# HGRN head loop: keys as one exponential, and input weights split during the first MLP

## The edit

**Keys.** The key (1-lb)·sigmoid(-f) is exp(-nlk), with nlk = max(f,0) + ln(1+exp(-|f|)) - log(1-lb), from the logarithm that the log-sigmoid already has. So `ck` = nlk + cum, and a key times a decay is one exponential of (reference - ck). `diff` writes the left halves as reference minus ck and the right halves as cum minus reference, and only the right halves get a product (q). `kd` and `kds` use ck in place of cum, and the exponential `ekd` is the decayed key. The plain key, for the diagonal, is one exponential into `lev[:, 1]`; the diagonal product moves one tile earlier, and `left1` and `left2` wait for it. The mean goes from VectorE into the scale and bias of ScalarE's Ln.

**Weights.** The 32 blocks of "in_odd" leave the stream. During the first MLP, groups 0 to 6, SP loads them into `p_raw`, GpSimd splits them with the same two instructions, and SP writes both halves to DRAM scratch; the loop then fetches w_hi and w_lo from there. The buffers lie where x lies, so x is written to DRAM at the boundary before the MLP (`x_parked`) and fetched back before its last group (`act_x_back`). The first group takes eight blocks, two after each of its blocks 4 to 7; groups 1 to 6 take four each, one after every second block.

The diff, cut to its core (renamed counters, declarations and step lists left out):

```diff
+AHEAD = "in_odd"
+AHEAD_BLOCKS = 32
+AHEAD_AFTER = {4: 2, 5: 2, 6: 2, 7: 2}
...
         def sp_weights(sp):
-            with sp.Fori(0, BLOCKS // 2) as i:
...
+            def load(split, n, b):
+                sp.wait_ge(w_ready, split + 1)
+                sp.dma_start(w_raw[:, b, :], block(io["w"], n)).then_inc(w_loaded[b], 16)
+
+            def ahead_in(e, b):
+                sp.wait_ge(p_ready, e + 1)
+                sp.dma_start(p_raw[:, b, :], block(io["w"], e + FIRST_BLOCK[AHEAD])).then_inc(p_loaded[b], 16)
+
+            def ahead_out(e, b):
+                sp.wait_ge(p_ready, e + (1 + LOOKBACK))
+                sp.dma_start(block(io["w_hi_scratch"], e), p_hi[:, b].bitcast(F32)).then_inc(p_stored[b], 16)
+                sp.dma_start(block(io["w_lo_scratch"], e), p_lo[:, b].bitcast(F32)).then_inc(p_stored[b], 16)
...
+            for j in range(8):
+                load(n0 + j, n0 + j, j % 2)
+                for _ in range(AHEAD_AFTER.get(j, 0)):
...
+                    ahead_in(e, e % 2)
+                    if e:
+                        ahead_out(e - 1, (e - 1) % 2)
+                    e += 1
+            with sp.Fori(1, GROUPS - 1) as g:
+                for j in range(8):
+                    load(g * 8 + (n0 + j), g * 8 + (n0 + j), j % 2)
+                    if j % 2:
+                        ahead_in(g * 4 + (4 + j // 2), (j // 2) % 2)
+                        ahead_out(g * 4 + (3 + j // 2), (j // 2 + 1) % 2)
...
+                    sp.wait_ge(unit_done, i * 2 + (LOOKBACK + FIRST_UNIT[AHEAD] - 1 + b))
...
+                    for w, scratch in ((w_hi, "w_hi_scratch"), (w_lo, "w_lo_scratch")):
+                        sp.dma_start(w[:, b]..., block(io[scratch], i * 2 + b)).then_inc(w_whole[b], 16)
...
+        def pool_ahead(pool, e, b, turn):
+            pool.wait_ge(p_loaded[b], turn)
+            pool.wait_ge(p_ready, e + LOOKBACK)
...
+                pool.wait_ge(p_stored[b], turn * 2 - 32)
+            pool.tensor_tensor(p_hi[:, b], p_raw[:, b, :], ones[:, 0:1].broadcast_to([P, KC * P]), ALU.mult
+                               ).then_inc(p_hi_made, 1)
+            pool.wait_ge(p_hi_made, e + 1)
+            pool.tensor_tensor(p_lo[:, b], p_raw[:, b, :], p_hi[:, b].bitcast(F32), ALU.subtract).then_inc(p_ready, 1)
...
-        PE_ORDER = ("g0 vturn g1 g2 g3 g4 diag score1 g5 ...
+        PE_ORDER = ("g0 vturn g1 g2 g3 diag g4 score1 g5 ...
...
-                step(f"diff{l}", TT_, lev[...], whole, ref, ALU.subtract)
+                step(f"left{l}", TT_, blocks(lev[:, l % 2], l, 0, n), ref, left, ALU.subtract)
+                step(f"right{l}", TT_, blocks(lev[:, l % 2], l, 1, n), right, ref, ALU.subtract)
...
-                ha.wait(dve, "sig_f", h)
+                ha.wait(dve, "ln1", h)
+                step("soft_neg", STT, ck[:], f, 0.0, soft, ALU.max, ALU.add)
+                step("nlk", dve.tensor_scalar, ck[:], ck[:], col(log_less), None, ALU.subtract)
...
-                step("key", dve.tensor_scalar, key[:], key[:], col(one_less), None, ALU.mult)
...
+                step("ck", TT_, ck[:], ck[:], cum[:], ALU.add)
...
-                ha.wait(dve, "ekd", h)
-                step("kdec", TT_, kdec, kdec, key[:], ALU.mult)
...
-                step(f"left{l}", TT_, blocks(x_, l, 0, n), blocks(x_, l, 0, n), blocks(key[:], l, 0, n), ALU.mult)
-                step(f"right{l}", TT_, blocks(x_, l, 1, n), blocks(x_, l, 1, n), blocks(q, l, 1, n), ALU.mult)
+                step(f"score_in{l}", TT_, blocks(x_, l, 1, n), blocks(x_, l, 1, n), blocks(q, l, 1, n), ALU.mult)
...
-            hv.wait(act, "out", h - 1)
-            step("sig_f", key[:], f, ACT.Sigmoid, scale=-1.0)
...
+            hv.wait(act, "nlk", h)
+            step("key", lev[:, 1], ck[:], ACT.Exp, scale=-1.0)
...
-            hv.wait(act, "mean_o", h)
-            step("ln_o", lev[:, 1], lev[:, 1], ACT.Ln)
+            ht.wait(act, "stat_o", h)
+            step("ln_o_p", t3(lev[:, 1])[:, 0:2], ps[:, 3:5, 0:TT], ACT.Ln, scale=1.0 / P, bias=eps[:, 0:1])
+            step("ln_o", t3(lev[:, 1])[:, 2], ps[:, CHS, 0:TT], ACT.Ln, scale=1.0 / P, bias=eps[:, 0:1])
...
-            mix0.scalar(act, x_ready(2))
-            mlp0.scalar(act)
+            mix0.scalar(act, x_ready(2), on_x=lambda e, k: e.dma_start(io["x_scratch"][k], x[:, k]).then_inc(x_parked, 16))
+            mlp0.scalar(act, before_last=lambda: act_x_back(act))
```

More of the change, by code:

```diff
@@ new lines, in sp_weights @@
+            with sp.Fori(1, GROUPS - 1) as g:
[4 more added lines that the diff above has]
+                        ahead_out(g * 4 + (3 + j // 2), (j // 2 + 1) % 2)
+            ahead_out(AHEAD_BLOCKS - 1, 1)
+            for j in range(8):
+                n = (GROUPS - 1) * 8 + n0 + j
+                load(n, n, j % 2)
+            for b in range(2):
+                sp.wait_ge(p_stored[b], 16 * AHEAD_BLOCKS)
@@ new lines, in sp_weights @@
+            with sp.Fori(0, AHEAD_BLOCKS // 2) as i:
+                for b in range(2):
+                    sp.wait_ge(unit_done, i * 2 + (LOOKBACK + FIRST_UNIT[AHEAD] - 1 + b))
+                    if b == 0:
+                        sp.wait_ge(w_ready, LOOKBACK + FIRST_SPLIT[AHEAD])
+                    for w, scratch in ((w_hi, "w_hi_scratch"), (w_lo, "w_lo_scratch")):
+                        sp.dma_start(w[:, b].rearrange("p k m -> p (k m)").bitcast(F32), block(io[scratch], i * 2 + b)
+                                     ).then_inc(w_whole[b], 16)
@@ L149, in pool_split @@
+            s0, n0 = FIRST_SPLIT["out_odd"], FIRST_BLOCK["out_odd"]
+            with sp.Fori(0, (BLOCKS - n0) // 2) as i:
+                for b in range(2):
+                    load(i * 2 + (s0 + b), i * 2 + (n0 + b), b)
         def pool_split(pool, count, b, turn_of_slot, free_at):
@@ L456, in scalar @@
                         self.act.done(act.activation(h_hi[:, j], sq[:, j % 2], ACT.Copy), f"hi{j}")
+                with act.Fori(0, GROUPS - 1) as g:
+                    group(g)
+                if before_last:
+                    before_last()
+                group(GROUPS - 1)
                 for m in range(KC):
@@ L1312, in build_trunk @@
         reset_in = at("reset_in", [P, T], R1 + 33792 + 4096)
-        V = ["logsig", "gap", "query", "floor", "key", "logf", "cum", "diff1"]
+        V = ["soft_neg", "nlk", "logsig", "gap", "query", "floor", "logf", "cum", "ck", "left1", "right1"]
         for _l in LEVELS:
-            V += ([f"diff{_l + 1}"] if _l < 7 else []) + [f"left{_l}", f"right{_l}"]
+            V += ([f"left{_l + 1}", f"right{_l + 1}"] if _l < 7 else []) + [f"score_in{_l}"]
             if _l == 1:
@@ L1332, in build_trunk @@
         VEC_ORDER = ("t0 floor t1 decay t2 level1 t3 t4 level2 gates t5 level3 decays t6 level4 t7 level5 level6 t8 level7 "
-                     "last t9 states result t10 mean t11 out").split()
+                     "last t9 states result t10 t11 out").split()
         T_ = []
@@ L1409, in vturn @@
                 he.wait(pe, "t8", h)
[L1410 removed]
+                ha.wait(pe, "ln_o", h - 1)
                 turn_all(v, 3, "vturn")
             def diag():
[L1414 removed]
+                hv.wait(pe, "query", h)
+                ha.wait(pe, "key", h)
                 ha.wait(pe, "vtok_s", h)
@@ L1418, in diag @@
                     cols = slice(c * P, c * P + w)
-                    mm = pe.matmul(chunk_out(5, c, w)[0:w], key[:, cols], q[:, cols], start=True, stop=True)
+                    mm = pe.matmul(chunk_out(5, c, w)[0:w], lev[:, 1, cols], q[:, cols], start=True, stop=True)
                 ht.done(mm, "diag")
@@ L1588, in states @@
                              ps[:, 5 + c % 2, 0:P], ALU.mult, ALU.add)
-            o, m = key, lev[:, 1]
+            o, m = ck, lev[:, 1]
             def result():
@@ L1611, in out @@
                      o[:], gnorm[:, 0:1], g, ALU.mult, ALU.mult)
-            pieces = dict(floor=floor, decay=decay, gates=gates, decays=decays, last=last_, states=states, result=result, mean=mean, out=out)
+            pieces = dict(floor=floor, decay=decay, gates=gates, decays=decays, last=last_, states=states, result=result, out=out)
             for l in LEVELS:
```

132 lines of the change are left out of this document (85 added, 47 removed).

## The computation

```python
log_f = logaddexp(log(max(lb, LOG_FLOOR)), log1p(-lb) + log_sigmoid(fz))
kf = (1.0 - lb) * sigmoid(-fz)
b = cumsum(log_f)                                   # in a chunk
scores = einsum('bthd,bshd,btshd->bhts', q, k, exp(b_t - b_s))   # causal
o = scores @ v + (q * exp(b)) @ S
S = exp(b_last) * S + (k * exp(b_last - b)).T @ v
o = o * rsqrt(mean(o * o) + eps) * gnorm_w * silu(g)
```

## The kernel as it stood

| | us |
|---|---|
| median of 3 runs (lowest to highest) | 3173.05 (3171.64 to 3179.79) |
| the profiled execution, in all | 3189.45 |
| its span, first to last instruction | 3187.6 |
| TensorE busy in the span | 2816.1 (88%) |
| VectorE, ScalarE, GpSimd busy | 1611.8, 548.6, 1022.0 |

### Its profile

How to read it: one execution, slowest core, us unless ns; L and a number is a source line. 1 busy time by engine, 2 the same in 40 slices (tenths; PEclk the granted TensorE clock), 3 DMA queues, 4 the chain that set the end, 5 groups by cost and what they waited for, 6 DMA issues and landing times.

```text
span 3187.6 us, 40512 instructions
## 1 busy us (share of the span) xinstructions
PE 2816.1 (88%) x16759; PEld 2660.5 (83%) x16759; DVE 1611.8 (51%) x1397; ACT 548.6 (17%) x691; POOL 1022.0 (32%) x432
## 2 busy tenths in 40 slices
PE   7959578799999999977889988886879999999995
PEld 6958458789999999976888888785869999999994
DVE  4923364463333333364777667777455323333336
ACT  3000162120000000022333332334122000000001
POOL 2313002444443344443222221120253434433444
PEclk9975568999999999988998998997989999999997
DMA  3151202101111111112111010110211111111111
GB/s 133 33 84 44 56 1 81 40 27 47 43 43 46 46 46 46 40 53 75 34 35 42 34 35 28 35 38 23 82 33 34 47 46 46 40 46 46 46 46 55
DMA packets 64817, 147.71 MB, mean 46 GB/s; under 512 B 20231, under 2 KB 31528, under 8 KB 64568
## 3 DMA queue, kind: packets, MB, share of 16 engines
q1 hardware_dynamic: 27072, 98.58, 9.4%
q10 hardware_dynamic: 37640, 47.66, 5.1%
HBM read 125.46 MB, written 20.73 MB: 46 GB/s over the span
## 4 chain that ended last, share of the span: by engine, by line
PE 69%; DVE 19%; ACT 4%; issue 4%; ACTq 2%; DMA 1%; POOL 0%; DVEq 0%; POOLq 0%
PE ps L204 47%; PE ps L1371 5%; DVE lev L1495 4%; PE ps L1429 3%; PE ps L213 3%; DVE x L315 2%; DVE raw L1495 2%; DVE h_lo L440 2%; PE ps L287 1%; PE ps L226 1%; DVE sq L1495 1%; ACT lev L1624 1%; PE ps L1469 1%; PE ps L1081 1%; DVE cum L1495 1%
## 5 line engine op out<-in xcount | busy, mean ns | idle before, releaser
L155 POOL TENSOR_TENSOR w_hi<-w_raw,ones 128x1024 fp32r<-128x1024 f32 x188 | 362.9, 1930 | 2012.8 <-PE ps L204 1151.5
L204 PE MATMUL ps<-a_hi,w_hi 128*128 128x352 f32 x2064 | 668.5, 324 | 15.0 <-DVE u_p L723 8.2
L204 PE MATMUL ps<-a_hi,w_lo 128*128 128x352 f32 x2064 | 666.0, 323 | 0.0
L204 PE MATMUL ps<-a_lo,w_hi 128*128 128x352 f32 x2064 | 663.9, 322 | 0.0
L157 POOL TENSOR_TENSOR w_lo<-w_raw,w_hi 128x1024 fp32r<-128x1024 f32 x188 | 531.8, 2829 | 14.8
L204 PEld LDWEIGHTS ps<-a_hi,w_hi 128*128 128x128 f32 x2064 | 388.5, 188 | 15.9 <-DVE u_p L723 8.5
L204 PEld LDWEIGHTS ps<-a_lo,w_hi 128*128 128x128 f32 x2064 | 391.2, 190 | 0.0
L204 PEld LDWEIGHTS ps<-a_hi,w_lo 128*128 128x128 f32 x2064 | 388.6, 188 | 0.0
L204 PE MATMUL ps<-h_hi,w_hi 128*128 128x352 f32 x1152 | 373.5, 324 | 0.1
L204 PE MATMUL ps<-h_hi,w_lo 128*128 128x352 f32 x1152 | 371.1, 322 | 0.0
L204 PE MATMUL ps<-h_lo,w_hi 128*128 128x352 f32 x1152 | 369.6, 321 | 0.0
(11 more groups left out here) (271 smaller groups left out, 4219.3 us busy)
## 6 DMA issues: line engine op xcount, KB each, us to landing
w_raw<-w SPq DMA_DIRECT2D x188, 512.0 KB, 3.6
x<-x ACTq DMA_DIRECT2D x16, 528.0 KB, 7.7
x_scratch<-x ACTq DMA_DIRECT2D x8, 528.0 KB, 2.7
x<-x_scratch ACTq DMA_DIRECT2D x8, 528.0 KB, 8.1
y<-x ACTq DMA_DIRECT2D x8, 528.0 KB, 2.7
state_s<-h_in ACTq DMA_DIRECT2D x8, 512.0 KB, 3.3
h_sample<-state_s ACTq DMA_DIRECT2D x8, 512.0 KB, 2.6
u_scratch<-u_p ACTq DMA_DIRECT2D x1, 2112.0 KB, 7.4
```

Source lines behind the costliest of these rows:

```text
L155: pool.tensor_tensor(hi, w_raw[:, b, :], ones[:, 0:1].broadcast_to([P, KC * P]), ALU.mult).then_inc(hi_made, 1)
L204: mm = pe.matmul(tiles[:, t], wt[:, b, w], at_[:, k, cols], start=(n == 0 and i == 0), stop=(n == len(ks) - 1 and i == 2))
```

## A guess before measuring

TensorE bounds the MLP; in head turns it stalls on VectorE, made late partly by GpSimd's splits. -93.0 -5 -1.9 +7 +2 +0.4 = -90.5 gives a 3082.5 us median, own range 3070 to 3096, wider range 3056 to 3112.

## On the chip

New time over old: 0.9729, so faster.

The changed kernel takes 3092.32 us in the median of four runs (3084.4 to 3095.64), the kernel before 3176.42 in four (3171.64 to 3184.75; the table ahead has the first three): a ratio of 0.9729, 95% interval 0.9698 to 0.9759. The profiled execution of it took 3095.64 us, with a span of 3093.8 against 3187.6 before, at a mean granted clock of 0.925.

A forecast was written before the change was run, and what follows sets the result against it.

The forecast's parts named there:

- The turns: Seven head turns: less VectorE work and no splits beside it shorten each from 94.1 to 80.8 us, -93.0 in all.
- The first unknown: First score of a turn: whether a 1.5 us stall still lowers the clock; taken as no, otherwise +1.6 us a turn.
- Last head: Eighth head turn, with no split beside its levels: only the shorter arithmetic counts, -5 us (between -3 and -7).
- The weights' fetch: Head turns: fetching a block's two halves takes about 6 us, hidden by at least three tiles, 11.5 us; no cost.
- The first group: First MLP, first group: eight extra splits and their writes delay block loads, +7 us, up to 13 with clock.
- The later groups: First MLP, later groups: second h_lo slowed beside an extra split, some 0.5 us a group, +2 us (0 to 4).
- The boundary: After the first MLP: the last sum of squares, 3.13 us beside a split, loses that split, -1.9 us.
- From span to median: Whole kernel: profiled execution becomes 3099 us; as before it lies 16 us above the median, giving a median of 3082.5.
- Small costs high: Rival: gains kept, but first stalls still lower the clock and the MLP groups cost 13 and 4; 3102 us, chance 0.18.
- The tail recovers: Rival: slowness in a turn's tail is inherited from earlier stalls, so seven turns give 25 us more; 3057 us, chance 0.09.
- VectorE is not relieved: Rival: VectorE operations are slow for another reason, only arithmetic helps, some 4.5 us a turn; 3146 us, chance 0.08.
- Starved: Rival: extra traffic through SP's queue starves the first MLP in every group, 156 us lost; 3229 us, chance 0.05.

The follow-up runs named there:

- the splits put back: Changed kernel, with GpSimd also repeating the two split instructions in the turns on data nobody reads: 3136.92 us, ratio 0.9884 to the kernel before.
- the fills beside them: Changed kernel, with GpSimd in the turns doing two write-only constant fills of an idle buffer at the places of a split: 3094.12 us in one execution.
- the weights alone: Changed kernel with the old key arithmetic, keeping the new weights path: 3120.98 us, ratio 0.9833 to the kernel before.
- the key arithmetic alone: Changed kernel with the old weights path, splits inside the turns, keeping the new keys: 3127.74 us, ratio 0.985 to the kernel before.
- the tile between: Changed kernel with the first group's extra splits spread over blocks 2 to 7, and tile g10 between sample products and state products: 3064.48 us, ratio 0.9643.

## Afterwards

### Why the prediction held, point by point

**The turns.** 80.85 us against 80.8, -92.7 in all against -93.0. Each step of the walk came out: the add into raw at 1.26 and the decays at 1.45, the first stall at 1.58 (about 1.5), no stall before score3, 0.48 before score6 (0.25), 58.67 to the first state product (58.4), and the tail unchanged. The first unknown, whether a stall of 1.5 us costs clock, went the way of the 1.50 row and not of the 1.92 row: the score behind 1.58 us took 2.05. What carried the forecast was that the last turn of before shows the same operations with no split beside them, so that every duration had a row.

**The splits as cause** was only argued from that comparison; the splits put back, and the fills beside them, have now shown it. The arithmetic was worth 5.6 us a turn instead of 4.5, the relief alone 8.4.

**Last head:** -4.6 against -5. **The weights' fetch** is hidden: the two halves landed after 3.8 and 4.7 us in the median, and among TensorE's waits from 1525 to 2180 us none is for a weight.

**The first group** is the term that was mis-sized: +14.0 against +7, beyond even the bound of 13. Three sizes in the step were low. From block to block it takes 15.2 to 15.4 us where I gave 12.7 to 15.2, since the load does land behind the two writes (5.25 us, near the 6.1 that I had as the end) and the issue of writes and load, from the end of the extra split at 748.32 to 749.50, takes 1.2 us where I had estimated 0.5. The wait for it, 7.6, is still under the 8.9 that I had as the end; but the lower clock after the stalls costs 6.4, where my upper end left it 13-8.9 = 4.1. The Trainium skill's rule on the order in one queue (DMA: Bandwidth & Descriptors, "Two DMAs through the same engine are not ordered") had been given with the 13; the landing of 5.25 us agrees with it, but doesn't tell it from a load that merely shared its way with the writes.

**The later groups** differ by +1.1 in all against +2, and that is one more of the pieces of 81.5 us in place of 80.4, which both kernels have: no cost shows. The second h_lo did become slow, as feared: "811.96 6.32 DVE L533" for two, where they took 4.62. But TensorE's waits for h_lo in the first MLP are 4.2 us in total, where they were 4.6 before: it takes those tiles up late enough that the slowness passes unseen. The term was uncertain in itself: 0.5 us over seven groups would be 3.5 and not 2, and no row stood behind the 0.5.

**The boundary** gave -4.6 against -1.9. The sum of squares fell from 3.13 to 1.27 as said. What I had not costed is what stands behind it: the first six products after it took 2.85 us in the chain instead of 3.90, and a later group of six 2.04 instead of 3.89, at a granted clock of 0.69 and 1.00 instead of 0.50 for both. The pause before them, shorter by 1.9 us, doesn't account for it: with the weights alone the sum also took 1.27 and the first six products 3.90, and with the key arithmetic alone it took 3.13 and the later six 2.04. What raised the clock there isn't shown, and these 2.7 us weren't foreseen. That parking x cost anything doesn't show.

**From span to median.** The sum stands against the profiled execution, where -90.5 met -93.8, and 3099 met 3095.64. That it came so near is luck in part: the first group cost 7 more than its term, and the boundary and the first and last rows of the table together gave 9.9 more than theirs. The step that failed by more is the last: I took 16 us off because the profiled execution of before lay that far above its median, as if the one of after had to lie so too. It lay 3.3 above its own. The median came at 3092.32, 9.8 above the number given and inside its range; by the medians of four runs each the change is worth 84.1 us.

**The rivals.** *Small costs high* was right for the first group and wrong for the clock after the first stall. *The tail recovers* fell: the tail kept its 22.4 us with the stalls nearly gone, and the tile between changed it where the relief had not. *VectorE is not relieved* fell: its price was 4.5 us a turn, and the change gave 13.2; with the splits put back a turn takes 88.1 us again. *Starved* fell: the later groups kept their 94 us while moving 112 GB/s.

### What to carry to other kernels

Look for the same operation once beside another engine's work and once without: the pair of rows prices the interference, and doing the other engine's work idly, on data that nobody reads, tests whether it is the cause. When work is moved into a stage with room, spread it over all of that stage; the mean room says nothing about four blocks in a row, and the stalls there were paid twice, as waiting and as clock. Don't carry the distance between one profiled execution and its median over to another kernel.

### What the runs showed of the hardware

A GpSimd operation that reads held a two-input VectorE operation until its own end (3.00 us instead of 1.26), while fills beside such operations cost nothing (the decays 1.45 with and without). A VectorE operation need not have two input tiles for that: with the splits put back, a step of `floor` with one input tile and two columns took 2.41 us instead of 0.83 in three of seven turns, beside a split. TensorE's granted clock also fell where it didn't wait: behind the sample products and the sample state products in a row, 24 matmuls took 6.10 us instead of 3.83 at a mean granted clock of 0.63, and with a full tile between the two, 3.92 at 1.00 in five of seven turns.
